# Turning token rows back behind the cross output products, with 32 KB down rows and block turns on VectorE

## The chip, the cores and the metric

The kernel runs on one core of one Trainium2 chip. The metric is device time in microseconds (us) from launch to end, the median over several runs. A profiled execution gives every instruction's start and length, counted from the start of the span.

## The reference

One decoder layer in fp32 for 256 prompt tokens and 8 sample tokens, D = 2048: a mixing block (dilated window attention and pooled channels), a cross attention, and a mixture of experts. Each adds to the residual rows. The change lies in the last part and at its border:

```python
xp = xp + _cross(...)                       # ends with o @ w_co
h = _rms(x, norm_g).reshape(N, D)
experts, gates = _route(h, ...)             # top 1 of 4 groups, then top 2 of 8 experts
a = jax.nn.silu(xe @ w_e_gate[e])           # xe: the rows of the tokens of expert e
b = xe @ w_e_up[e]
y = (a * b) @ w_e_down[e]                   # added to the tokens' rows, times their gates
```

There are 32 experts, each with gate and up weights of 2048 x 512 and down weights of 512 x 2048, 12.6 MB together.

## The kernel before

The program is written out by hand for each engine, with semaphores between them; each engine runs its own list in order. SP issues the weight loads, ScalarE copies and evaluates functions (and issues DMAs that copy the old caches to the outputs), VectorE does the rest of the elementwise work, GpSimd issues small loads. Activations stand turned, channels on partitions: `xT` is [128, 16 tiles, 264 tokens].

**The cross output.** PE makes 16 output tiles of 264 tokens (L1032, 4 products each). VectorE adds each to `xT` (L1867). Two tiles later PE adds that tile's part of the router logits (`route`, L1012). Behind tiles 5, 9 and 13 and behind the last, `rows_back(j)` (L1016) turns four tiles of `xT` back to token rows by PE's transpose (L1023) and, for the sample tokens, by products with the identity (L1025). ScalarE copies each bank twice, into `xn` (rows for the experts, L1486) and into `x3` (residual rows, L1489). The last group runs behind the logits; 14 warm-up products with the identity follow (`keep_busy`, L1057), until VectorE has chosen each token's experts. Two products give each pair its position in its expert (`pos`, L1063, L1064). VectorE then makes `pick`, a matrix of zeros and scales that gathers up to 32 tokens of an expert.

**An expert's pass.** `gather(i)` (L1079) multiplies `pick` with `xn` into bank 0, as 4 x 32 partitions of 512 channels. ScalarE copies it (L1513), PE turns it (`turn_rows`, L1087), VectorE scales it into `XT` (L2023). Gate and up are done in two halves of 8 channel tiles (L1150); the weights of a half lie in one slot of a ring, and the slot is refilled when `gu_used` says that PE is through. ScalarE takes the exponential (L1522), VectorE four operations (L2057 to L2063) to the hidden block, PE turns it (L1160), ScalarE copies it (L1524). PE turns the gates (`turn_gates`, L1095) and multiplies by the down weights (L1182) out of the third slot. `combine` (L1103) adds an expert's results to the tokens one expert later, VectorE adds them to `x3` (L2033, L2030). All of gather, row turns and combine for the next and last expert lie between these steps. More than 32 tokens of an expert go to overflow blocks: VectorE counts them (`blocks_over`, `slots_over`) with one product of PE between (L1189). Before the first expert that product and VectorE's reading of it stand ahead of the gate and up products.

**Loads.** SP issues, per expert, half 0 when half 0 of the expert before is used, half 1 likewise, and down when the down products of the expert before are done:

```python
for half in range(2):
    sp.wait_ge(gu_used[half], i)
    gate_up(i, e, half)          # 128 partitions x 16 KB for gate, the same for up: rows 16p + 8*half ...
sp.wait_ge(dn_used, i)
down(i, e)                       # 4 rows of 8 KB in each partition: rows p, p+128, p+256, p+384
```

Expert 0's second half waits for the end of the cross output (its slot holds `w_co`, L525). Expert 1's weights come in quarters as expert 0 frees them (L528 to L530); expert 1's down rows lie elsewhere (L517). The last expert's last loads are cut into quarters too.

## Time and profile before

| | |
|---|---|
| runs, median (lowest to highest) | 1549.89 us (1549.20 to 1556.62), 3 runs |
| profiled execution, its time | 1553.96 us |
| its span | 1552.1 us |
| PE busy | 1255.0 us, 81% |
| VectorE, ScalarE busy | 500.3 us (32%), 194.7 us (13%) |
| moved by DMA | 608.85 MB, mean 392 GB/s |
| mean granted clock of TensorE | 0.931 |

Times in the rows are microseconds from the start of the span. A matmul in fp32 shows as more than one entry, so a count can be twice the number of instructions in the program. The number in brackets at a row's end is the idle time of the engine before it and what ended it. "DMA" in a slice or window is the mean busy share of 16 DMA engines. The granted clock is a share of 2.4 GHz: 1.00 is 2.4 GHz and 0.50 is 1.2 GHz.

### The profile page before, as it was taken

The numbers are of one execution on the slowest core, as the hardware profiler recorded it, in microseconds if no ns is written. First come the engines' busy times: TensorE is split into PE (matmuls) and PEld (weight loads), VectorE is DVE, ScalarE is ACT, GpSimd is POOL, SyncE is SP. The second block draws the span as 40 slices with busy tenths as digits, with TensorE's granted clock in tenths as the row PEclk, the third lists the DMA queues.
The fourth block names the chain that finished last, engine by engine and source line by source line (L and its number), as shares of the span: only waits on it lengthen the run. The fifth ranks groups of instructions, "written<-read, shape, count | busy, mean of one in ns | idle before, by whom it ended". The sixth has DMA issues, their size and how long they took to land.

```text
span 1552.1 us, 23601 instructions
## 1 busy us (share of the span) xinstructions
PE 1255.0 (81%) x10109; PEld 654.6 (42%) x10109; DVE 500.3 (32%) x1043; ACT 194.7 (13%) x466; POOL 59.6 (4%) x111
## 2 busy tenths in 40 slices
PE   7999999998998999877776766766776776776676
PEld 4444467765877766322222222222222222222222
DVE  2301155740103224333323323323323323332333
ACT  3200113311111233000000000000000000000000
POOL 2000022221000000000000000000000000000000
PEclk9999999999999999898989988988999899898998
DMA  9999999999999998899999999999999999999997
GB/s 352 312 375 365 356 327 391 359 319 388 383 392 350 316 409 291 336 424 425 427 427 424 429 427 423 428 427 425 427 427 425 427 427 425 426 427 426 424 428 292
DMA packets 114606, 608.85 MB, mean 392 GB/s; under 512 B 11262, under 2 KB 14485, under 8 KB 79849
## 3 DMA queue, kind: packets, MB, share of 16 engines
q1 hardware_dynamic: 72603, 479.04, 74.9%
q10 hardware_dynamic: 34550, 100.80, 17.8%
q0 software_dynamic: 7408, 28.37, 5.1%
q8 instruction: 34, 0.56, 0.1%
q14 instruction: 11, 0.09, 0.0%
HBM read 603.16 MB, written 106.18 MB: 457 GB/s over the span
## 4 chain that ended last, share of the span: by engine, by line
DMA 52%; PE 44%; DVE 2%; issue 1%; SPq 1%; ACT 0%; DVEq 0%; ACTq 0%
DMA ring<-in_w_e_up_dram 45%; PE pb L1150 11%; PE pb L660 9%; PE pb L905 6%; PE pb L746 4%; DMA ring<-in_w_out_dram 2%; DMA ring<-in_w_in_dram 2%; DMA ring<-in_w_cq_dram 2%; PE pb L1032 2%; PE pb L923 2%; PE pb L688 2%; PE pb L666 1%; SPq L490 1%; PE pb L1182 1%; PE pb L1012 1%
## 5 line engine op out<-in xcount | busy, mean ns | idle before, releaser
L1150 PE MATMUL pb<-ring,xT 128*32 128x256 f32 x4096 | 312.6, 472 | 194.0 <-DMA ring<-in_w_e_up_dram 191.5
L1150 PEld LDWEIGHTS pb<-ring,xT 128*32 128x32 f32 x4096 | 154.8, 134 | 374.9 <-DMA ring<-in_w_e_up_dram 236.1
L2033 DVE TENSOR_TENSOR Z<-pb,Z 128x512 f32<-128x512 f32 x248 | 153.7, 683 | 357.9 <-PE pb L1103 357.9
L660 PE MATMUL pb<-ring,hreg 128*128 128x512 f32 (+1 forms) x320 | 125.3, 551 | 0.0
L1182 PE MATMUL pb<-ring,xT 128*32 128x512 f32 x960 | 110.9, 603 | 0.0
L1103 PE MATMUL pb<-xT 32*128 32x512 f32 x744 | 102.9, 623 | 0.0
L1079 PE MATMUL pb<-Z,xT 128*32 128x512 f32 (+1 forms) x768 | 94.9, 608 | 0.0
L660 PEld LDWEIGHTS pb<-ring,hreg 128*128 128x128 f32 x320 | 60.3, 190 | 61.8 <-issue 60.2
L905 PE MATMUL pb<-hreg,ring 128*128 128x264 f32 x320 | 78.0, 401 | 4.7 <-DMA ring<-in_w_out_dram 4.7
L746 PE MATMUL pb<-hreg,ring 128*128 128x264 f32 x320 | 75.3, 395 | 2.1 <-DMA ring<-in_w_in_dram 2.1
L1522 ACT ACTIVATE xT<-pb 128x128 f32<-128x128 f32 x32 | 8.9, 277 | 523.0 <-PE pb L1150 523.0
L905 PEld LDWEIGHTS pb<-hreg,ring 128*128 128x128 f32 x320 | 62.2, 199 | 15.7 <-DMA ring<-in_w_out_dram 5.2
L746 PEld LDWEIGHTS pb<-hreg,ring 128*128 128x128 f32 x320 | 61.2, 193 | 14.5 <-DMA ring<-in_w_in_dram 2.5
L2030 DVE TENSOR_TENSOR Z<-pb,Z 128x512 f32<-128x512 f32 x31 | 21.4, 692 | 98.9 <-PE pb L1103 98.9
L1182 PEld LDWEIGHTS pb<-ring,xT 128*32 128x32 f32 x960 | 28.5, 111 | 55.8 <-issue 55.2
L2057 DVE TENSOR_SCALAR xT<-xT 128x128 f32<-128x128 f32 x32 | 7.3, 227 | 137.3 <-ACT xT L1522 137.3
L905 PE MATMUL pb<-Z,ring 128*128 128x264 f32 x192 | 45.3, 386 | 0.0
L1160 PE MATMUL pb<-ident,xT 128*128 128x128 f32 x32 | 10.5, 329 | 39.9 <-DVE xT L2063 39.9
L1786 DVE TENSOR_TENSOR xT<-pb,xT 128x264 f32<-128x264 f32 x16 | 6.9, 432 | 104.7 <-PE pb L905 104.7
L1087 PE MATMUL pb<-ident,xT 128*128 128x128 f32 x128 | 20.1, 280 | 25.3 <-ACT xT L1513 25.3
L1079 PEld LDWEIGHTS pb<-Z,xT 128*32 128x32 f32 (+1 forms) x768 | 18.4, 108 | 51.3 <-issue 47.5
L905 PEld LDWEIGHTS pb<-Z,ring 128*128 128x128 f32 x192 | 36.5, 190 | 6.2
(337 smaller groups left out, 1135.8 us busy)
## 6 DMA issues: line engine op xcount, KB each, us to landing
ring<-in_w_e_gate_dram SPq DMA_DIRECT2D x61, 2048.0 KB, 19.0
ring<-in_w_e_up_dram SPq DMA_DIRECT2D x61, 2048.0 KB, 23.5
ring<-in_w_e_down_dram SPq DMA_DIRECT2D x30, 4096.0 KB, 22.0
out_win_k_sample_dram<-in_cache_win_k_dram ACTq DMA_DIRECT2D x24, 1536.0 KB, 14.1
out_win_v_sample_dram<-in_cache_win_v_dram ACTq DMA_DIRECT2D x24, 1536.0 KB, 15.1
ring<-in_w_in_dram SPq DMA_DIRECT2D x7, 4096.0 KB, 29.2
ring<-in_w_out_dram SPq DMA_DIRECT2D x4, 4096.0 KB, 34.3
out_win_k_sample_dram<-in_cache_win_k_dram ACTq DMA_DIRECT2D x8, 1488.0 KB, 15.8
```

What stands on the lines that cost most here:

```text
L660: last = mm(bk[:, 0:n], xt[:, k, tile * P:tile * P + P], w[:, k, 0:n], start=(k == 0), stop=(k == KT - 1))
L688: last = mm(bk[:, :], hmT[:, k, tile * P:tile * P + P], wk(CK)[:, k, :], start=(k == 0), stop=(k == KT - 1))
L746: last = mm(bk[:, 0:TOK], w[:, k, :], hT[:, k, :], start=(k == 0), stop=(k == KT - 1))
L905: last = mm(bk[:, 0:TOK], w[:, k, :], mix(k), start=(i == 0), stop=(i == KT - 1))
L923: last = mm(bk[:, 0:TOK], wk(CQ)[:, k, XD * h:XD * h + XD], xT[:, k, :], start=(k == 0), stop=(k == KT - 1))
L1032: last = mm(pb[o % 4][:, 0:TOK], wo[:, h, P * o:P * o + P], oT[:, h, :], start=(h == 0), stop=(h == XH - 1))
L1079: last = mm(pb[0][32 * c:32 * c + 32, :], pick[0:n, t, :], xn[0:n, t, 512 * c:512 * c + 512], start=(t == 0), stop=(t == 2))
L1103: last = mm(out, GT[r, cols], yo[r, :], start=True, stop=True)
L1150: last = mm(pb[1][32 * c:32 * c + 32, 0:256], XT[:, k % 4, 32 * (k // 4):32 * (k // 4) + 32], w[:, :, k8, P * c:P * c + P], start=(k == 0) ...
L1182: last = mm(pb[3][32 * c:32 * c + 32, :], aT[:, 32 * f:32 * f + 32], w[f][:, 512 * c:512 * c + 512], start=(f == 0), stop=(f == 3))
L2030: last = V.tensor_tensor(x3s, banks[0][:, :], x3s, ALU.add)
L2033: last = V.tensor_tensor(d, banks[c][:, :], d, ALU.add)
```

## The change

1. `rows_back` leaves the loop over the 16 output tiles. Unit u turns four tiles for one half of the prompt tokens, by products with the identity in place of PE's transpose; `sample_rows_back(j)` does the sample tokens. Unit 0 stands between the last two router products, the others behind the logits, in place of the 14 warm-up products. ScalarE copies each unit once, unpermuted, into `xn`; the residual rows are copied from `xn` later (`rows_kept`), before expert 1.
2. Down weights: partition p takes rows 4p to 4p + 3, one run of 32 KB. The hidden block is turned so that its columns follow the same order.
3. The gathered rows and the hidden block are turned by VectorE in blocks of 32 x 32, straight out of PSUM for the rows. The PE turns, and ScalarE's copies behind them, go.
4. The overflow product moves behind expert 0's first half, ten warm-up products stand ahead of expert 0, the order of VectorE's work around it changes, and PE's order inside an expert: gather and gate turns no longer wait for the hidden block. The routing scratch moves from `xT` to `s_in`.

```diff
+            def rows_back(u):
+                j, t = u // 2, u % 2
+                if u >= 4:
+                    pe.wait_ge(xn_ready, u - 3)
+                for i in range(4):
+                    last = mm(ROWS[u % 4][:, P * i:P * i + P], xT[:, 4 * j + i, P * t:P * t + P], ident[:], start=True, stop=True)
+                last.then_inc(back_filled, 1)
+            def sample_rows_back(j):
+                for i in range(4):
+                    last = mm(pb[7][32 * j:32 * j + NB, P * i:P * i + P], xT[:, 4 * j + i, SEQ:TOK], ident[:], start=True, stop=True)
+                last.then_inc(sample_filled, 1)
...
-                if o >= 5 and o % 4 == 1:
-                    rows_back((o - 5) // 4)
             route(KT - 2)
+            rows_back(0)
             route(KT - 1)
...
-            rows_back(3)
+            rows_back(1)
+            sample_rows_back(0)
+            for j in range(1, 4):
+                rows_back(2 * j)
+                rows_back(2 * j + 1)
+                sample_rows_back(j)
...
-            keep_busy(14)
             pe.wait_ge(pairs_ready, 1)
...
             def gather(i):
                 pe.wait_ge(pick_ready, i + 1)
                 if not (isinstance(i, int) and i == 0):
-                    pe.wait_ge(xt_ready, i)
+                    pe.wait_ge(xe_turned, i)
                 for t in range(3):
                     n = P if t < 2 else NB
+                    if t == 1 and not (isinstance(i, int) and i < 2):
+                        pe.wait_ge(y_added, 3 * i - 4)
...
                     last.then_inc(gu_used[half], 1)
+                    if first and half == 0:
+                        pe.wait_ge(over_cols_ready, 1)
+                        mm(pb[3][:, 0:NE], ones[0:NE, :], over_cols, start=True, stop=True).then_inc(over_filled, 1)
...
-                pe.wait_ge(hid_ready, i + 1)
-                nc.tensor.transpose(pb[2][:, 0:P], hid, ident[:]).then_inc(hidT_filled, 1)
                 if not last_of_all:
                     gather(i + 1)
                     if not first:
-                        pe.wait_ge(y_added, 3 * i - 1)
-                    turn_rows(i + 1)
-                    if not first:
                         combine_in_turn(i, 2)
+                if not first:
+                    pe.wait_ge(gt_ready, i)
+                turn_gates(i)
                 pe.wait_ge(hidT_ready, i + 1)
-                turn_gates(i)
...
             gather(0)
-            turn_rows(0)
-            pe.wait_ge(over_cols_ready, 1)
-            mm(pb[1][:, 0:NE], ones[0:NE, :], over_cols, start=True, stop=True).then_inc(over_filled, 1)
-            pe.wait_ge(over_done, 1)
+            keep_busy(10)
             expert(0)
+            pe.wait_ge(back_copied, 3)
             expert(1)
...
-                sp.dma_start(slot2.rearrange("p (k n) -> p k n", k=4), src.rearrange("(k p) n -> p k n", p=P))\
+                sp.dma_start(slot2, src.rearrange("(p k) n -> p (k n)", k=4))\
...
+            def rows_kept():
+                for j in range(4):
+                    last = copy(x3s[32 * j:32 * j + NB, :], pb[7][32 * j:32 * j + NB, :])
+                last.then_inc(back_copied, 1)
+                act.wait_ge(xn_ready, 12)
+                for t in range(2):
+                    copy(x3[:, t, :], xn[:, t, :]).then_inc(back_copied, 1)
...
             def rows_in(i):
-                dve.wait_ge(xt_filled, i + 1)
-                V.tensor_tensor(XT.rearrange("p j (c s) -> p j c s", c=4), pb[0][:, :].rearrange("p (j c s) -> p j c s", j=4, c=4),
-                                gE[:].rearrange("p (c j) -> p j c", j=4).unsqueeze(3).to_broadcast([P, 4, 4, 32]),
+                dve.wait_ge(xe_filled, i + 1)
+                V.transpose(xe.rearrange("p (k s) -> p k s", k=KT), pb[0][:, :].rearrange("p (q k) -> p k q", k=KT))\
+                    .then_inc(xe_turned, 1)
+                dve.wait_ge(xe_turned, i + 1)
+                V.tensor_tensor(XT, xe.rearrange("p (k s) -> p k s", k=KT), gE[:].unsqueeze(2).to_broadcast([P, KT, BLK]),
                                 ALU.mult).then_inc(xt_ready, 1)
...
+                dve.wait_ge(hid_ready, i + 1)
+                V.transpose(aT.rearrange("p (f s) -> p f s", f=4), hid.rearrange("p (q f) -> p f q", f=4)).then_inc(hidT_ready, 1)
...
             choose(0)
+            rows_in(0)
             weights_of_pairs()
             blocks_over()
-            rows_in(0)
             slots_over()
```

PE's order, from output tile 12 of the cross output to the position products, before (`pb` are the PSUM banks, `wr` the router weights, `LT` lies in `wr`; a count is of instructions):

```order
L1023 MATMUL pb<-ident,xT 128x128 x8
L1023 MATMUL pb<-ident,xT 8x128 x4
L1025 MATMUL pb<-ident,xT 8x128 x4
L1032 MATMUL pb<-hreg,ring 128x264 x4
L1012 MATMUL pb<-xT,wr 36x264
...
L1012 MATMUL pb<-xT,wr 36x264 x3
L1044 MATMUL pb<-ones,Z 128x1 x2
...
L1057 MATMUL pb<-ident 128x128 x14
L1063 MATMUL pb<-xT,ones 128x128
```

and with the change:

```order
L1038 MATMUL pb<-hreg,ring 128x264 x4
L1015 MATMUL pb<-xT,wr 36x264 x2
L1025 MATMUL pb<-ident,xT 128x128 x4
L1015 MATMUL pb<-xT,wr 36x264
L1049 MATMUL pb<-ones,Z 128x1 x2
...
L1031 MATMUL pb<-ident,xT 8x128 x4
L1025 MATMUL pb<-ident,xT 128x128 x8
...
L1071 MATMUL pb<-s_in,ones 128x128
```

The turns have left the tile loop; behind it 32 row products and 16 sample products (in units of 4) stand where one group of turns and 14 warm-up products stood.

PE's order around expert 0, from the gather to its down products, before:

```order
L1079 MATMUL pb<-Z,xT 32x512 x12
L1087 MATMUL pb<-ident,xT 128x128 x4
L1189 MATMUL pb<-xT,ones 128x32
L1150 MATMUL pb<-ring,xT 32x256 x64
L1160 MATMUL pb<-ident,xT 128x128
...
L1095 MATMUL pb<-ident,xT 128x128 x2
...
L1182 MATMUL pb<-ring,xT 32x512 x16
```

and with the change:

```order
L1067 MATMUL pb<-ident 128x128 x9
L1088 MATMUL pb<-Z,xT 32x512 x12
L1067 MATMUL pb<-ident 128x128 x10
L1152 MATMUL pb<-ring,xT 32x256 x32
L1159 MATMUL pb<-xT,ones 128x32
...
L1097 MATMUL pb<-ident,xT 128x128 x2
...
L1185 MATMUL pb<-ring,xT 32x512 x16
```

The overflow product (L1189, now L1159) has moved from ahead of gate and up to between their halves, and no turn of rows or of the hidden block is left on PE.

VectorE's order in the same place, with the change (before, the block turn was not there and the scaling by `gE` stood behind the last of these rows):

```order
L2010 TENSOR_SCALAR slots<-slots 128x6
L2021 STREAM_TRANSPOSE xT<-pb 128x512
L2024 TENSOR_TENSOR xT<-xT,gE 128x512
L1956 TENSOR_REDUCE s_in<-s_in 128x3
...
L1968 SCALAR_TENSOR_TENSOR xT<-xT 128x32 x7
...
L1971 TENSOR_SCALAR xT<-tri,xT 32x32
```

The weights of the pairs and the overflow count now come behind the block turn, so behind the gather.

## Rows read from the trace of the kernel before

**Rows 1.** The page's 40 equal slices: GB/s that the DMA engines moved.
```profile
GB/s 352 312 375 365 356 327 391 359 319 388 383 392 350 316 409 291 336 424 425 427 427 424 429 427 423 428 427 425 427 427 425 427 427 425 426 427 426 424 428 292
```
**Rows 2.** Chain that ended last, in order of time: start us, us, what.
```profile
690.64 5.17 PE pb L1150 x64
...
1487.68 5.39 PE pb L1150 x64
```
**Rows 3.** Windows: length, busy us of PE, PEld, DVE, ACT, POOL; clock, DMA, GB/s.
```profile
619.00:625.00 6.00, 5.44 (x54) 2.54 (x57) 5.04 (x19) 0.00 (x0) 0.00 (x0) 0.50 0.26 76
645.00:649.00 4.00, 4.00 (x68) 1.89 (x64) 0.62 (x2) 0.00 (x0) 0.00 (x0) 1.00 0.34 72
```
**Rows 4.** Timeline, SP's issues around experts 0 and 1: start us, us, engine, line.
```profile
623.50 0.33 SPq L499 DMA_DIRECT2D ring<-in_w_e_gate_dram  x1
...
647.46 0.35 SPq L490 DMA_DIRECT2D ring<-in_w_e_gate_dram  x1
```
**Rows 5.** Timeline, PE from the cross output's end to expert 0.
```profile
593.71 2.05 PE L1032 MATMUL pb<-hreg,ring 128*128 128x264 f32 x8
596.26 1.53 PE L1023 MATMUL pb<-ident,xT 128*128 128x128 f32 x12
597.72 1.04 PE L1025 MATMUL pb<-ident,xT 128*8 128x128 f32 x8
598.68 2.05 PE L1032 MATMUL pb<-hreg,ring 128*128 128x264 f32 x8
...
601.23 2.05 PE L1032 MATMUL pb<-hreg,ring 128*128 128x264 f32 x8
...
608.09 3.39 PE L1057 MATMUL pb<-ident 128*128 128x128 f32 x28
611.32 0.47 PE L1063 MATMUL pb<-xT,ones 128*128 128x128 f32 x2
...
613.95 2.91 PE L1079 MATMUL pb<-Z,xT 128*32 128x512 f32 x24
...
619.80 9.84 PE L1150 MATMUL pb<-ring,xT 128*32 128x256 f32 x128 [0.56 <-DVEq L1981]
```
**Rows 6.** Timeline, ScalarE: first copy of a bank of token rows.
```profile
606.35 0.58 ACT L1486 COPY Z<-pb 128x512 f32<-128x512 f32 x1 [0.35 <-PE pb L1023]
```
**Rows 7.** Timeline, VectorE from the pair weights to the pick of expert 1.
```profile
614.89 0.16 DVE L1958 TENSOR_REDUCE xT<-xT 128x3 f32<-128x12 f32 x1
...
618.48 0.67 DVE L2023 TENSOR_TENSOR xT<-pb,gE 128x512 f32<-128x512 f32 x1
...
619.27 0.19 DVE L1979 TENSOR_SCALAR xT<-pb 128x32 f32<-128x32 f32 x1
...
625.62 0.26 DVE L2011 TENSOR_TENSOR xT<-xT,st 128x96 f32<-128x96 f32 x1
```
**Rows 8.** Timeline, PE: second gather, down of expert 0, first half of expert 1.
```profile
632.20 4.58 PE L1079 MATMUL pb<-Z,xT 128*32 128x512 f32 x24
...
638.45 5.34 PE L1182 MATMUL pb<-ring,xT 128*32 128x512 f32 x32
...
643.60 3.64 PE L1150 MATMUL pb<-ring,xT 128*32 128x256 f32 x64
```
**Rows 9.** Timeline, the last expert: results, hidden block, down.
```profile
1531.91 2.11 PE L1103 MATMUL pb<-xT 32*128 32x512 f32 x16
...
1533.93 0.29 DVE L2063 TENSOR_TENSOR xT<-pb,xT 128x128 f32<-128x128 f32 x1
...
1535.48 3.66 PE L1129 MATMUL pb<-ring,xT 128*32 128x512 f32 x24
```
**Rows 10.** Timeline, PE: second half of an expert in the loop.
```profile
700.44 5.33 PE L1150 MATMUL pb<-ring,xT 128*32 128x256 f32 x64 [3.62 <-DMA ring<-in_w_e_up_dram]
```
**Rows 11.** DMA queues in 30 to 34 us, w_cv alone: packets, MB, share.
```profile
q1 hardware_dynamic: 54, 1.77, 102.6%
```
**Rows 12.** The page's DMA issues: count, KB each, us to landing.
```profile
ring<-in_w_e_down_dram SPq DMA_DIRECT2D x30, 4096.0 KB, 22.0
```

More of the change, by code:

```diff
@@ L300, in hybrid_decoder_layer @@
         rt2 = xfree[:, 3528:4224]
+        pairs, before = s_flat[:, 408:504], s_flat[:, 504:632]
+        group_exp, second_exp = s_flat[:, 686:698], s_flat[:, 698:701]
         over_cols = rt2[0:NE, 480:480 + NE]
@@ L1014, in route @@
                     last.then_inc(logits_filled, 1)
-            def rows_back(j):
-                for t in range(3):
-                    n = P if t < 2 else NB
-                    if j:
-                        pe.wait_ge(back_copied, 3 * j - 2 + t)
-                    for i in range(4):
-                        last = turn(pb[5 + t][0:n, P * i:P * i + P], xT[:, 4 * j + i, P * t:P * t + n], ident[:])
-                    for i in range(4 if t == 2 and j else 0):
-                        last = mm(pb[7][32 * j:32 * j + NB, P * i:P * i + P], xT[:, 4 * j + i, SEQ:TOK], ident[:], start=True, stop=True)
-                    last.then_inc(back_filled, 1)
+            def rows_back(u):
[9 more added lines that the diff above has]
+                last.then_inc(sample_filled, 1)
             for o in range(KT):
@@ L1081, in gather @@
                 last.then_inc(xe_filled, 1)
-            def turn_rows(i):
-                pe.wait_ge(xe_ready, i + 1)
-                for j in range(4):
-                    last = nc.tensor.transpose(pb[0][:, P * j:P * j + P], xe[:, P * j:P * j + P], ident[:])
-                last.then_inc(xt_filled, 1)
             def turn_gates(i):
@@ L1497, in _ @@
                     cache_part()
-                if o >= 5 and o % 4 == 1:
-                    rows_back((o - 5) // 4)
             act.wait_ge(logits_filled, 1)
@@ L1502, in _ @@
             roots(st[:, 3:6], st[:, 6:9])
[L1503 removed]
+            for u in range(8):
+                rows_back(u)
+            for j in range(4):
+                sample_rows_back(j)
             assert parts == 8 * NB, parts
             act.wait_ge(exp_in, 1)
[L1506 removed]
+            nc.scalar.activation(group_exp, group_exp, ACT.Exp).then_inc(exp_out, 1)
             act.wait_ge(exp_in, 2)
[L1508 to L1513 removed]
+            nc.scalar.activation(second_exp, second_exp, ACT.Exp).then_inc(exp_out, 1)
+            rows_kept()
             def block_out(i):
@@ L1928, in _ @@
             m1, m2 = best[:, :, 0:1], best[:, :, 1:2]
-            pairs, before = R(0, NE), rt[:, 96:224]
+            pairs = R(408, NE, s_flat)
             link(TT(pairs, oh1, oh2, ALU.add))
```

69 lines of the change are left out of this document (27 added, 42 removed).

## The prediction, on record before the change was run

> **What bounds the kernel now.** I read the page's 40 slices first, then the chain of waits, the windows, and the timelines of the two places where the chain leaves the DMA. A slice is 38.8 us. From slice 18 on (about 660 us) nearly every slice moves 423 to 429 GB/s [rows 1]: the expert loop streams weights without a pause. The chain shows the beat: the first half of an expert's gate and up weights lets PE start at 690.64, and 27 experts later at 1487.68 [rows 2], so one expert takes 797.04 / 27 = 29.52 us. Nothing that only makes PE, VectorE or ScalarE quicker inside this loop can show. Three things can: the bytes' own pace, the moment at which the unbroken stream begins, and the tail behind the last byte.
>
> The stream begins late. DMA was 0.26 busy in 619 to 625 and 0.34 busy in 645 to 649 [rows 3]. In the first gap the queue waits for a free quarter of the ring, issued at 623.50, when expert 0 has used it. In the second it waits for expert 2's first half, issued at 647.46, when expert 1 has used that half [rows 4]. From there to the end it is bytes. So the quantity to follow is the time of that last issue.
>
> **The end of the cross output.** A turn of one block is one PE pass and a product with the identity two: 12 turns appear as x12, 4 products as x8 [rows 5]. Passes took 3.39 / 28 = 0.121 us in the warm-up products and 1.04 / 8 = 0.130 us in the sample products [rows 5]. Before, the loop over 16 output tiles held 3 x 12 turns and 2 x 4 products, 52 passes. With one group of 20 passes a tile takes 598.68 - 593.71 = 4.97 us, without it 601.23 - 598.68 = 2.55 [rows 5]; that is 2.42 per 20 passes and about 6.3 us for 52. They leave the loop, so the second half of expert 0's weights is issued about 6.3 us sooner.
>
> But the routing does not come sooner. Between the loop's end and the position products at 611.32 [rows 5] PE had 20 turning passes and 28 warm-up passes. It now has 8 row units of 4 products and 4 sample units of 4 products, 96 passes: 48 more, 5.8 to 6.2 us. The position products move from 611.32 to about 611.1. I cost this part at nothing: what was taken out ahead of them comes back ahead of them. ScalarE must copy 12 units before the first gather may start; at 0.58 us each [rows 6] the last row copy ends near 610.7 and four sample copies near 613.0. The nine warm-up products keep the gather 2.63 us behind the position products as before (613.95 - 611.32), at 613.7, so 0.7 us of cover is left; beyond it each late us would be paid once.
>
> **The first two experts.** The gather ends at 613.7 + 2.91 = 616.6 [rows 5]. Then 20 passes of warm-up run to 619.0, while VectorE turns the 128x512 block and scales it. The trace has no block turn; the nearest row is the 128x512 operation out of PSUM at 0.67 us [rows 7], so I take 0.67 for each of the two, done near 618.2. Bounds: 0.3 (the row of a 128x128 operation [rows 9]) and 1.5 for the turn; both end by 619.1. So expert 0 starts near 619.1, against 619.80 before.
>
> It starts warm, which is the gain here. Before, PE had only short pieces with pauses between 616.86 and 619.80, the granted clock was 0.50, the 1.2 GHz level, in 619 to 625 [rows 3], and expert 0's 128 passes took 9.84 us [rows 5]; 64 such passes took 3.64 us in expert 1 [rows 8]. Now the first quarter is free at 619.1 + 1.8 = 620.9 instead of 623.50, the half at 622.7.
>
> Then VectorE decides. Weights of pairs and overflow counting were done under the gather; now they follow the block turn. They took from 614.89 to 618.48 [rows 7], so they end near 621.8, in time for the overflow product, which PE now issues behind the half at 622.7. But from the reading of that product (619.27) to the end of the next pick (625.62 + 0.26) VectorE needed 6.6 us [rows 7], so the pick for expert 1 comes at 623.3 + 6.6 = 629.9, while gate and up end at 626.6. PE idles 3.3 us. Gather: 2.91 [rows 5] or, as before behind an idle of 2.3 us (629.64 to 632.20), 4.58 [rows 8]. Gate turns: 3 passes, 0.4, I take 0.6. Down: 5.34 as in the slow row [rows 8], 3.4 by the ratio of the two gathers. The turned hidden block is no limit: gate to hidden took 1534.22 - 1531.91 = 2.3 us in the tail [rows 9], its VectorE part ends near 632.4. Expert 1 so starts between 636.8 and 640.4, against 643.60. The idle of 3.3 us is longer than the 2.3 us that stood before the slow gather, so I take a value nearer the slow end, 639.4: **4.2 us** sooner (3.2 to 6.8). The issue at 647.46 moves with it, to 643.3. The quarters of expert 1, 8.39 MB at 427 GB/s = 19.6 us behind an issue at 620.9, are through by 640.6 plus the delay to the first byte, so they do not hold it back. ScalarE's copies into the residual rows (4 x 0.58, and two of 2048 columns, about 4 x 0.58 each) end near 622, long before expert 1 waits for them.
>
> **The longer rows.** PE waits for each half, and half 1 follows half 0 by 700.44 - 690.64 = 9.80 us [rows 2, 10]. An expert is two halves of 16 KB rows and a down load of 8 KB rows, so down took 29.52 - 19.60 = 9.92. Per DMA engine that is 16 packets against 32: 0.12 / 16 = 7.5 ns each. With 32 KB rows there are 8, and 24 x 7.5 ns = 0.18 us go. A second price: the w_cv load is already made of 32 KB rows; 54 packets took 1.026 x 16 x 4 us, 1.216 us each [rows 11], 8 of them 9.73 us, 0.19 less than 9.92. The two agree. There are 30 full down loads [rows 12], 29 of them (experts 2 to 30) in the unbroken stream: **5.4 us**. Bounds: 0, and 0.25 each (7.2).
>
> The Trainium skill ("DMA: Bandwidth & Descriptors", "Why small descriptors are slow (HBM only)") states a fixed overhead of about 3 cycles per packet; with the 850 MHz of its section "Where 436 GB/s comes from" my estimate is 3.5 ns, 24 x 29 of which are 2.5 us, and the sum would be 2.9 us smaller. The rows give twice that per packet, so I go by the rows.
>
> **The loop and the tail.** Inside the loop turns of rows and of the hidden block leave PE and ScalarE, and two block turns (0.67 and 0.29) join VectorE. The gather now stops after its first third until VectorE has added the results of two experts back. All of it lies under PE's wait for weights, 3.62 us at one half alone [rows 10]. If that cover went, each us over would cost 29 us. In the tail the gate turns came behind the hidden block's turn: PE was free at 1531.91 + 2.11 = 1534.02, the hidden block was ready at 1533.93 + 0.29 = 1534.22, and down began at 1535.48 [rows 9]. Now the gate turns run meanwhile, and down can begin near 1534.65: **0.8 us** (0, if the last weights are late, to 0.8).
>
> **Sum.** 4.2 + 5.4 + 0.8 = 10.4 us. The profiled execution took 1553.96 us, which makes 1543.6. It stands 4.1 us over the median of the runs shown, 1549.89, and I carry the difference over: 1539.5 us, 0.67% less.
>
> **The rivals.** *The row length buys nothing*, because the engines' pace is not set by packets, or a 32 KB row is cut up. For: the stream already runs near one figure in every slice. Against: the packets of w_cv, and the 0.12 us between down and a half. 4.2 + 0.8 = 5.0 us, 1544.9. Chance 0.09. With the smaller price per packet that the skill's sentence gives, 7.5 us, 1542.4: chance 0.05.
>
> *The first experts gain nothing*: the clock falls in spite of the warm-up, or VectorE's longer list costs all that the warm start gives. For: pick for expert 1 is late by 3.3 us. Against: PE has no pause from the loop to expert 0. 5.4 + 0.8 = 6.2 us, 1543.7. Chance 0.12.
>
> *Slower: the longer rows read worse.* Sixteen engines then walk rows that start 32 KB apart. It decides from 9.92 + 5.0 / 29 = 10.09 us for a down load on. Priced at 391 GB/s, a slice of an earlier stage with its engines as busy [rows 1], a load takes 10.73 us: 29 x 0.81 = 23.5 us more, less 5.0, 1568.4. Against: the gate and up halves already start 32 KB apart in HBM and ran at 4.19 MB / 9.80 us = 428 GB/s. Chance 0.06. The skill's same page, "Latency and other measured facts", warns of slow copies when rows lie a large power of two apart; its figures begin at 512 KB, and the halves here show no such loss at 32 KB.
>
> **How the numbers follow.** All three terms as forecast: 0.68. About 0.5% (7.7 us, 1542.1) is what a measurement of this kernel can tell from no change. The forecast case spans 8.4 to 14.6 us and is faster throughout; the three small-gain rivals (0.26) lie within 0.5%, though some of the second may still pass it. Faster 0.70, same 0.24, slower 0.06. The range runs from the forecast's far end, 1534.5 with some room, to the rival without the row gain: 1534 to 1545. Outside are the slower rival and mishaps, under 0.2.
>
> **What would show it.** Right: a beat of 29.33 us; position products near 611 in spite of an expert 0 load issued near 597; granted clock 1.00 through expert 0's gate and up; PE idle about 3 us before the second gather; expert 2's first half issued near 643. Wrong: a beat of 29.5 (no row gain) or above (worse reads); expert 0 at half clock, or expert 1 starting past 642.

## The result, and the profile after

| | before | changed |
|---|---|---|
| median (runs) | 1551.42 us (20) | 1544.56 us (20) |
| lowest to highest | 1548.09 to 1556.62 us | 1540.65 to 1553.67 us |
| profiled execution; its span | 1553.96; 1552.1 us | 1548.9; 1547.1 us |
| mean granted clock in it | 0.931 | 0.886 |

The ratio is 0.9959 with an interval of 0.9946 to 0.9972: 0.41%, or 6.4 us (4.3 to 8.4), where 10.4 us were forecast. 1544.56 us lies inside the range that was given, near its upper end, and the gain lies under the 0.5% from which the forecast counted it as faster, though the interval is clear of no change. The forecast time, 1539.5 us, is 5.1 us too low: 3.5 of that are missing gain (10.4 against 6.9 between these medians), and 1.5 stand in the starting point, because the median of 20 runs before lies that much over the 1549.89 us of three.

PE's timeline in the changed kernel, from the position products to the second half of expert 3 (start us, us, engine, line, tiles, count, idle before and what ended it); it answers to [rows 5, 8, 10]:

```profile
561.35 5.58 PE L1038 MATMUL pb<-hreg,ring 128*128 128x264 f32 x24 [0.49 <-issue]
...
614.43 0.49 PE L1071 MATMUL pb<-s_in,ones 128*128 128x128 f32 x2
...
622.36 3.66 PE L1152 MATMUL pb<-ring,xT 128*32 128x256 f32 x64
...
633.06 2.92 PE L1088 MATMUL pb<-Z,xT 128*32 128x512 f32 x24 [3.11 <-DVE xT L2009]
...
639.89 3.64 PE L1152 MATMUL pb<-ring,xT 128*32 128x256 f32 x64
...
655.12 2.27 PE L1088 MATMUL pb<-Z,xT 128*32 128x512 f32 x12 [3.03 <-DVE Z L2033]
...
700.11 5.13 PE L1152 MATMUL pb<-ring,xT 128*32 128x256 f32 x60 [3.55 <-DMA ring<-in_w_e_up_dram]
```

The first row is the start of the cross output loop, which I use as zero from here on, because what lies ahead of it scatters: in 15 profiles it began between 554.0 and 564.3, and the five of kernels built on the kernel before average 559.0, the ten built on the changed one 559.6. No cost of the change shows ahead of it. Behind that zero the position products come at 53.1 (52.8 before [rows 5]), expert 0 at 61.0, expert 1 at 78.5 (85.1 before), and half 1 of expert 3 lands at 138.8 (141.9 before).

The windows around expert 0, which answer to [rows 3] (us; PE, PEld, DVE, ACT, POOL busy; clock; DMA share; GB/s):

```profile
619.00:622.00 3.00, 3.00 (x28) 2.16 (x27) 1.83 (x5) 2.95 (x4) 0.00 (x0) 1.00 0.00 0
622.00:625.00 3.00, 3.00 (x56) 1.85 (x59) 2.52 (x15) 2.14 (x2) 0.00 (x0) 1.00 0.02 5
```

In this profile PE has no pause and the granted clock stays at 1.00, the 2.4 GHz level, where it was 0.50. Of VectorE's new operations, the 128x512 block turn took 0.72 us and the scaling 0.69 (0.67 taken for each):

```profile
620.07 0.72 DVE L2021 STREAM_TRANSPOSE xT<-pb 128x512 f32<-128x512 f32 x1 [1.94 <-PE pb L1088]
620.82 0.69 DVE L2024 TENSOR_TENSOR xT<-xT,gE 128x512 f32<-128x512 f32 x1
```

At the other end, PE's timeline from half 1 of expert 30 to the last expert, first changed, then before:

```profile
1491.20 5.77 PE L1152 MATMUL pb<-ring,xT 128*32 128x256 f32 x64 [5.06 <-DMA ring<-in_w_e_up_dram]
...
1507.08 3.64 PE L1185 MATMUL pb<-ring,xT 128*32 128x512 f32 x32
1515.35 3.87 PE L1152 MATMUL pb<-ring,xT 128*32 128x256 f32 x36 [4.62 <-issue]
1521.11 1.92 PE L1152 MATMUL pb<-ring,xT 128*32 128x256 f32 x28 [1.89 <-issue]
```

```profile
1497.47 3.66 PE L1150 MATMUL pb<-ring,xT 128*32 128x256 f32 x64 [3.37 <-DMA ring<-in_w_e_up_dram]
...
1517.98 3.59 PE L1150 MATMUL pb<-ring,xT 128*32 128x256 f32 x27 [4.89 <-DMA ring<-in_w_e_up_dram]
1523.51 3.80 PE L1150 MATMUL pb<-ring,xT 128*32 128x256 f32 x37 [1.94 <-issue]
```

The beat is (1491.20 - 700.11) / 27 = 29.30 us (29.52 before, 29.33 forecast). But from the landing of expert 30's half 1 to the span's end the changed kernel takes 55.9 us, where before took 54.6: PE stands for 4.62 us at the branch to the last expert and for 1.89 more within its first products, on "issue", that is, on nothing that the profile shows.

### The profile page after: what moved, and what is told of

It is laid out like the page before. It is cut to its first block, busy times and chain, and to the rows that moved or that the text cites. A ratio compares the mean times of both kernels' runs of the same rounds, so it can differ in the third digit from the quotient of the medians.

```text
span 1547.1 us, 23248 instructions
## 1 busy us (share of the span) xinstructions
PE 1287.2 (83%) x9965; PEld 636.1 (41%) x9965; DVE 535.3 (35%) x1107; ACT 168.1 (11%) x396; POOL 59.6 (4%) x111
## 4 chain that ended last, share of the span: by engine, by line
DMA 51%; PE 45%; DVE 1%; issue 1%; SPq 1%; ACT 0%; ACTq 0%; DVEq 0%
DMA ring<-in_w_e_up_dram 43%; PE pb L1152 11%; PE pb L663 9%; PE pb L908 6%; PE pb L749 4%; DMA ring<-in_w_out_dram 2%; DMA ring<-in_w_in_dram 2%; DMA ring<-in_w_cq_dram 2%; PE pb L1038 2%; PE pb L926 2%; PE pb L691 2%; PE pb L669 1%; SPq L493 1%; PE pb L1185 1%; PE pb L1015 1%
## 5 line engine op out<-in xcount | busy, mean ns | idle before, releaser
L1152 PE MATMUL pb<-ring,xT 128*32 128x256 f32 x4096 | 282.0, 436 | 126.6 <-DMA ring<-in_w_e_up_dram 120.1
L1152 PEld LDWEIGHTS pb<-ring,xT 128*32 128x32 f32 x4096 | 141.9, 125 | 287.1 <-DMA ring<-in_w_e_up_dram 157.9
L1088 PE MATMUL pb<-Z,xT 128*32 128x512 f32 (+1 forms) x768 | 137.8, 811 | 94.7 <-DVE Z L2033 91.6
L1105 PE MATMUL pb<-xT 32*128 32x512 f32 x744 | 169.3, 752 | 0.0
L1185 PE MATMUL pb<-ring,xT 128*32 128x512 f32 x960 | 139.2, 732 | 0.0
L1185 PEld LDWEIGHTS pb<-ring,xT 128*32 128x32 f32 x960 | 32.4, 131 | 80.2 <-issue 79.5
L1105 PEld LDWEIGHTS pb<-xT 32*128 32x128 f32 x744 | 30.5, 154 | 67.0 <-issue 67.0
L1527 ACT COPY xT<-pb 128x264 f32<-128x264 f32 x32 | 12.1, 378 | 315.5 <-PE pb L1097 315.5
L926 PE MATMUL pb<-xT,ring 128*128 128x264 f32 x128 | 31.2, 405 | 10.2 <-DVE ring L1795 8.3
```

Of the source, the lines that this page charges most:

```text
L926: last = mm(bk[:, 0:TOK], wk(CQ)[:, k, XD * h:XD * h + XD], xT[:, k, :], start=(k == 0), stop=(k == KT - 1))
L1088: last = mm(pb[0][32 * c:32 * c + 32, :], pick[0:n, t, :], xn[0:n, t, 512 * c:512 * c + 512], start=(t == 0), stop=(t == 2))
L1105: last = mm(out, GT[r, cols], yo[r, :], start=True, stop=True)
L1152: last = mm(pb[1][32 * c:32 * c + 32, 0:256], XT[:, k, :], w[:, :, k8, P * c:P * c + P], start=(k == 0), stop=(k == KT - 1))
L1185: last = mm(pb[3][32 * c:32 * c + 32, :], aT[:, 32 * f:32 * f + 32], w[f][:, 512 * c:512 * c + 512], start=(f == 0), stop=(f == 3))
```

## The experiments

Two theories at first. **A**: the forecast gain is there, and is lost again at two waits: the gather's new wait for VectorE's additions, and the pause at the branch. **B/C**: those are covered or scatter, and a term of the sum is smaller than taken. All medians, with the ratio to the kernel before measured beside it:

| kernel | median us (runs) | ratio, interval |
|---|---|---|
| e0 changed again | 1546.77 (12) | 0.9963, 0.9943 to 0.9983 |
| e1 whole gather | 1545.37 (12) | 0.9958, 0.9940 to 0.9976 |
| e2 branch early | 1543.12 (7) | 0.9940, 0.9914 to 0.9965 |
| e3 8 KB rows | 1554.37 (12) | 1.0006, 0.9986 to 1.0026 |
| b1, b2 before again | 1554.60, 1550.64 (1 each) | |
| e4 row turns | 1540.08 (6) | 0.9939, 0.9921 to 0.9958 |
| e5 joined | 1539.36 (6) | 0.9933, 0.9914 to 0.9952 |
| e6 before kept busy | 1546.40 (12) | 0.9958, 0.9938 to 0.9979 |
| e7 changed not kept busy | 1544.93 (12) | 0.9955, 0.9939 to 0.9971 |
| e8 turns, branch, gather | 1538.07 (6) | 0.9905, 0.9880 to 0.9929 |
| e9 before shifted | 1548.70 (12) | 0.9972, 0.9951 to 0.9992 |
| e10 changed shifted | 1547.09 (12) | 0.9974, 0.9957 to 0.9991 |

And the landmarks of one profile of each, in us behind its loop start (worked out from PE's timelines; "tail" is from the landing of expert 30's half 1 to the end):

| profile | expert 1 begins | half 1 of expert 3 | half 1 of expert 30 | end | tail |
|---|---|---|---|---|---|
| before | 85.1 | 141.9 | 939.0 | 993.6 | 54.6 |
| b1 | 85.1 | 142.0 | 938.9 | 993.6 | 54.7 |
| b2 | 80.1 | 137.1 | 934.2 | 990.5 | 56.3 |
| e6 | 81.7 | 138.5 | 935.6 | 987.3 | 51.8 |
| e9 | 80.4 | 139.3 | 936.3 | 989.1 | 52.8 |
| changed | 78.5 | 138.8 | 929.9 | 985.8 | 55.9 |
| e0 | 80.1 | 137.7 | 928.6 | 983.5 | 54.8 |
| e7 | 79.4 | 136.8 | 927.6 | 981.9 | 54.3 |
| e10 | 78.5 | 136.7 | 927.9 | 986.4 | 58.5 |
| e3 | 82.9 | 140.9 | 938.0 | 992.5 | 54.5 |
| e1 | 80.3 | 136.8 | 928.0 | 982.0 | 53.9 |
| e2 | 79.9 | 137.5 | (no wait) | 981.1 | |
| e4 | 76.3 | 134.4 | 925.5 | 978.7 | 53.2 |
| e5 | 79.5 | 136.0 | 927.0 | 978.3 | 51.3 |
| e8 | 79.6 | 136.1 | 927.2 | 978.5 | 51.3 |

**e0, the changed kernel again.**

> The changed kernel once more, as the yardstick of this call. Its ratio to the kernel before should fall in 0.9946 to 0.9972. In its profile PE should stop 3.0 us within the gather of expert 2 (waiting for VectorE's additions), the DMA should have a gap near 663 to 672, and PE should stand 4.6 us ahead of the last expert's first half. If the cross output loop again begins 2.8 us later than before's 558.5, the changed code costs that ahead of the loop; if it begins within 1 us of it, the profiled run's late start was scatter.

The loop began at 564.25, later still: scatter. The gather stopped for 3.46 us and the branch for 4.23, but the DMA gap near 663 to 672 was not there (0.96 to 1.02 in the windows). So a gap as wide as that belonged to the one profiled run. Expert 1 began at 80.1, for the clock fell behind PE's idle of 3.12 us and the second gather ran slow:

```profile
635.96 4.49 PE L1088 MATMUL pb<-Z,xT 128*32 128x512 f32 x24 [3.12 <-DVE xT L2009]
```

It took 2.9 us in three of the ten profiles built on the changed kernel and 3.9 to 5.7 in the other seven.

**e1, the gather runs through.** Its sample rows come second, and only its last product waits:

```diff
-                for t in range(3):
+                for t in (0, 2, 1):
...
-                    if t == 1 and not (isinstance(i, int) and i < 2):
-                        pe.wait_ge(y_added, 3 * i - 4)
                     for c in range(4):
+                        if t == 1 and c == 3 and not (isinstance(i, int) and i < 2):
+                            pe.wait_ge(y_added, 3 * i - 4)
```

> The gather runs through before PE waits for VectorE's additions (11 of its 12 products ahead of the wait, one behind it). Theory A, that the stall in the gather gave half of the first experts' gain back: the DMA gap of 663 to 672 shrinks from 2.9 us to under 1.5, PE ends expert 30's down about 2.5 us sooner so that less of the pause ahead of the last expert shows, and the time falls by 3 to 6 us against the changed kernel (ratio to before near 0.993). Theory B, that the stall lies under the wait for weights as the prediction said: time within 1 us of the changed kernel. Theory C, that the shortfall is scatter or lies ahead of the expert loop: the gap stays as it is.

The page's group of the gather shows what went: 94.7 us of idle time ahead of it in the changed kernel, then 35.5 in this one, and the mean clock rose from 0.886 to 0.929.

```profile
L1088 PE MATMUL pb<-Z,xT 128*32 128x512 f32 (+1 forms) x768 | 137.8, 811 | 94.7 <-DVE Z L2033 91.6
```

```profile
L1088 PE MATMUL pb<-Z,xT 128*32 128x512 f32 (+1 forms) x768 | 133.0, 612 | 35.5 <-DVE Z L2033 32.4
```

Half 1 of expert 3 lands 0.8 us sooner than in e0, the end comes 1.5 us sooner, and the intervals of the two kernels overlap almost wholly. Theory A's 3 to 6 us do not show. From expert 3 on the 59 us less idle time buy nothing, because the loop waits for bytes: the beat is 29.30 us with and without them. What the stop, the gather's wait for VectorE's additions, does cost lies ahead of that. SP issues expert 2's first half here, changed and then e1:

```profile
643.74 0.35 SPq L493 DMA_DIRECT2D ring<-in_w_e_gate_dram  x1
```

```profile
643.28 0.35 SPq L493 DMA_DIRECT2D ring<-in_w_e_gate_dram  x1
```

From this issue to the landing of half 1 of expert 3 it takes 52.7 us in e1, and 52.6 in e5 and e8, which have no stop or the same short one. The six other profiles with 32 KB rows, all with the stop, take 53.5 to 56.4 (56.4 changed, 53.7 in e0); before, b1 and b2, without the stop and with 8 KB rows, take 53.0 to 53.1. So by these profiles the stop costs 1 to 2 us once, behind that issue, and 3.7 in the profiled run; the medians do not separate it.

**e2, the branch one expert earlier** on PE:

```diff
-            with pe.Fori(2, NE - 1) as i:
+            with pe.Fori(2, NE - 2) as i:
                 expert(i)
...
             with pe.If(n_over > 0):
+                expert(NE - 2)
...
             with pe.Else():
+                expert(NE - 2)
                 expert(NE - 1, last_of_all=True)
```

> On PE, the branch between the overflow case and the last expert stands one expert earlier: expert 30 is written out in both arms, instead of being the loop's last pass. Theory A, that the 4.6 us ahead of the last expert are the price of the branch, hidden before under the wait for weights and uncovered now: the pause appears ahead of expert 30, where PE then waits less for that expert's second half (5.1 us before it), the last expert's first half starts within 1 us of its landing, and the time falls by 3 to 4.6 us (ratio to before near 0.993). Rival: the pause belongs to the last expert's own code and is found there again: no gain, or a loss of 1 to 2 us for one more expert of code that isn't in the loop.

The pause went with the branch, ahead of expert 30, and neither pause is left in the last expert:

```profile
1479.34 6.52 PE L1152 MATMUL pb<-ring,xT 128*32 128x256 f32 x64 [3.24 <-issue]
...
1507.43 3.63 PE L1152 MATMUL pb<-ring,xT 128*32 128x256 f32 x64
```

The end lies 2.3 us ahead of e0's and the median 3.6 under it. By the medians alone this isn't separated from e0; with e5 and e8 below, in which the branch stands as early and whose tails are 51.3 us, it is shown that the first pause belongs to the branch. The tails with the branch in its old place are 53.2 to 55.9 us in e4, e1, e7, e0 and the changed kernel, so the pauses cost some 2 to 5 us at the end.

**e3, 8 KB rows** with the changed mapping:

```diff
-                sp.dma_start(slot2, src.rearrange("(p k) n -> p (k n)", k=4))\
-                    .then_inc(dn_landed, 16)
+                for f in range(4):
+                    sp.dma_start(slot2[:, D * f:D * f + D], src.rearrange("(p k) n -> p k n", k=4)[:, f])\
+                        .then_inc(dn_landed, 16)
```

> The same mapping of rows, but each down load in four DMAs with 8 KB rows, so the change without its second part. If the longer rows are worth what the beat says, the beat goes from 29.30 back to 29.5 us and the time rises by about 6 us against the changed kernel (ratio to before near 1.000, between 0.998 and 1.002). If the row length buys nothing and the beat shortened for another reason, the beat stays at 29.3 and the time within 1 us of the changed kernel's.

The second halves of experts 3 and 30:

```profile
703.72 6.05 PE L1153 MATMUL pb<-ring,xT 128*32 128x256 f32 x64 [5.05 <-DMA ring<-in_w_e_up_dram]
...
1500.84 3.66 PE L1153 MATMUL pb<-ring,xT 128*32 128x256 f32 x64 [1.77 <-DMA ring<-in_w_e_up_dram]
```

797.12 / 27 = 29.52 us, the beat of before, and the ratio is 1.0006. Every profile with 8 KB rows has a beat of 29.52 (before, b1, b2, e3, e6, e9), every one with 32 KB rows in which it can be read 29.29 to 29.30. The row term is shown: from expert 3 to 30 the 27 passes take 797.0 us before and 791.1 changed, 5.9 us less, 0.22 each. It goes with the size of the rows and not with their order in memory, for e3 reads its 8 KB rows in another order than before and has the same beat. And the packets themselves show it: in the loop's traces one of 8 KB takes 314 ns and one of 32 KB 1218, so four small ones take 38 ns longer than a large one, 0.30 us over a load, of which 0.22 reach the beat.

But e3 has everything else of the change, and no gain is left for it: by its interval the rest is worth at most 2.2 us, where 5.0 were forecast. So it was the first experts' term that had to be looked at. (In e3's own profile the second gather took 5.50 us and expert 1 began late, at 82.9.)

**b1 and b2, the kernel before again.**

> The kernel before, profiled again. Its cross output loop began at 558.51 and its last instruction ended 993.6 us later. Five profiles of kernels that share the changed kernel's first part put the loop's start between 554.0 and 564.3. If the scatter of the runs lies ahead of that loop, this profile ends 992.5 to 994.5 us behind its own loop start, whatever that is, and the changed kernel's saving behind the loop start is 8 to 10 us in each pair. If instead the stretch behind the loop start varies by 2 us or more in one kernel, the saving read from single profiles is not worth more than the medians.

> As for the run ahead of it: a third profile of the kernel before. Loop start between 551 and 565 us by either theory. If the change costs something ahead of the loop, the starts of before stand lower as a group than 554.0 to 564.3 (mean 560.3 of five); if not, they fall among them.

b1 repeats the profile that I had. b2 does not. PE's timeline in b2, and the window in which the clock came back:

```profile
619.34 8.44 PE L1150 MATMUL pb<-ring,xT 128*32 128x256 f32 x128 [0.57 <-DVEq L1981]
...
634.93 3.64 PE L1182 MATMUL pb<-ring,xT 128*32 128x512 f32 x32
638.39 3.64 PE L1150 MATMUL pb<-ring,xT 128*32 128x256 f32 x64
```

```profile
622.00:625.00 3.00, 3.00 (x60) 1.66 (x56) 2.58 (x9) 0.00 (x0) 0.00 (x0) 0.98 0.43 115
```

The clock fell in 619 to 622 as in [rows 3], but came back in 622 to 625, where it was 0.50 in b1. Expert 0 took 8.44 us instead of 9.84, gather and down ran at 2.91 and 3.64 us instead of 4.58 and 5.34 [rows 8], and expert 1 began at 80.1, as in the changed kernel, which it does without any change. e9 repeats it (8.70 us, 80.4). **Theory D**: whether the kernel before loses the 5 us ahead of expert 1 is a matter of the run. How often stays open: two of the four profiles with this code up to expert 1 lose them (before and b1), two do not (b2 and e9). The runs' mean clocks do not say it either. Of the 86 runs of before whose clock is listed, the 39 at 0.932 or below average 4.4 us more than the 47 above; but the 20 runs of the changed kernel, divided the same way at 0.884, differ by 3.8, and its expert 0 was warm in both profiles. So such a split shows other scatter too.

**e6, before with PE kept busy** ahead of expert 0 (13 idle products):

```diff
             gather(0)
+            keep_busy(5)
             turn_rows(0)
+            keep_busy(3)
...
+            keep_busy(5)
             pe.wait_ge(over_done, 1)
```

> The kernel before, with 13 idle products filling PE's three pauses between the first gather and expert 0, and nothing else: the change's warm start of expert 0 alone. Theory D, that the clock ahead of expert 0 is a matter of the run in the kernel before (expert 0 took 9.84 and 9.81 us in two profiles and 8.44 in the third, where expert 1 began 80.1 us behind the loop start instead of 85.1): the granted clock stays at 1.00 through expert 0, expert 1 begins 79 to 81 us behind the loop start in this profile too, and of the runs fewer end late: the median falls by 0 to 3 us (ratio 0.998 to 1.000), much less than the 4.2 to 5 us of the profiled pair. Rival, that the first experts' term was sized rightly for all runs: the median falls by 4 us or more (ratio under 0.9975).

```profile
619.34 7.11 PE L1150 MATMUL pb<-ring,xT 128*32 128x256 f32 x128
```

Expert 0 is warm (down behind it was slow again, 5.34 us, so that expert 1 began at 81.7), half 1 of expert 3 lands at 138.5, 3.5 us ahead of the profile with the fallen clock and 1.4 behind b2. The ratio went by the rival, 0.9958. But 3 us of this profile's gain lie at the other end: its tail is 51.8 us, and there is no second pause among the last expert's first products, only a wait for bytes.

```profile
1512.37 6.63 PE L1150 MATMUL pb<-ring,xT 128*32 128x256 f32 x64 [4.20 <-DMA ring<-in_w_e_up_dram]
```

So either the idle products moved PE's code to a better place, or warmth reaches that far; e9 tells them apart.

**e9 and e10, the code shifted.** 13 idle products between expert 1 and the loop, in before and in the changed kernel:

```diff
             expert(1)
+            for _ in range(13):
+                mm(pb[1][:, 3 * P:4 * P], ident[:], ident[:], start=True, stop=True)
```

> The kernel before with the same 13 idle products at another place, between expert 1 and the loop, where PE waits for weights later on: everything behind them in PE's program stands as much further on as in the kernel that was kept busy, but expert 0 isn't warmed. Theory F, that the second pause of 1.9 us among the last expert's first products (behind 27 of its 64 in the kernel before) hangs on where PE's instructions lie: the last expert's first half runs without that pause, as in the kernel kept busy, the stretch from the landing of expert 30's second half to the end is 51 to 52.5 us (54.7 and 56.3 before), expert 1 still begins 80 or 85 us behind the loop start as the run has it, and the time falls by 2 to 4 us (ratio 0.9975 to 0.9985). Rival, that the warm start made the whole gain of the kernel kept busy (ratio 0.9958): the pause is there again, and the ratio is within 0.999 to 1.001.

> The changed kernel with 13 idle products at the same place. By theory F the second pause (1.89 us behind 36 products) goes and the stretch from the landing of expert 30's second half to the end falls from 54.3 to 55.9 us to 51 to 53; the time falls by 1.5 to 3 us (ratio 0.993 to 0.995). By the rival nothing changes (0.995 to 0.997). The first pause, 4.2 to 4.8 us at the branch, is expected to stay by both.

e9's tail is 52.8 us, with one pause of 2.64 us behind the first product, though its expert 0 isn't warmed. Its ratio of 0.9972 against e6's 0.9958 leaves some 2 us for the warmth, and the intervals overlap. e10's second pause is not gone but doubled, and stands elsewhere:

```profile
1510.63 1.83 PE L1152 MATMUL pb<-ring,xT 128*32 128x256 f32 x10 [4.30 <-issue]
1516.40 5.45 PE L1152 MATMUL pb<-ring,xT 128*32 128x256 f32 x54 [3.94 <-issue]
```

Its tail is 58.5 us. Its ratio, 0.9974, is no better than the changed kernel's, where theory F had forecast 0.993 to 0.995. Place and length of the second pause hang on where the code lies, in both directions: theory F's mechanism is shown, its forecast for e10 was wrong. Expert 0 is warm in the changed kernel and in e10 alike, so warmth does not decide it. What is fixed is the second pause's end: in the nine profiles that have both pauses it comes 5.4 to 5.8 us behind the end of the first (1516.40 - 1510.63 = 5.8 here, 1521.11 - 1515.35 = 5.8 in the changed kernel), though 10 products stand between them here, 27 in before, 36 in the changed kernel and 56 in e7. The fewer products stand in that stretch, the longer is the second pause.

**e7, the changed kernel without `keep_busy(10)`** ahead of expert 0.

> The changed kernel without the ten idle products ahead of expert 0, so that PE has a pause of 2.5 us there. If the warm start matters, the clock falls to 0.50 in expert 0 in this profile, its first half takes 5 to 7 us instead of 3.66, the free quarter is issued 1.5 to 3 us later behind the loop start, and the time rises by 1 to 3 us against the changed kernel (ratio 0.997 to 0.999). If it is covered by PE's wait of 3.1 us for the pick of expert 1, expert 1 begins within 1 us of 78.5 to 80.1 behind the loop start and the time stays.

```profile
616.56 5.35 PE L1152 MATMUL pb<-ring,xT 128*32 128x256 f32 x64 [1.56 <-DVE xT L2023]
...
628.95 2.91 PE L1088 MATMUL pb<-Z,xT 128*32 128x512 f32 x24 [3.11 <-DVE xT L2008]
```

The clock fell (0.69 in 619 to 622), yet expert 0 started 0.8 us sooner, the same wait of 3.1 us for the pick of expert 1 followed, and expert 1 began at 79.4. The ten products ahead of expert 0 buy nothing that these runs can tell.

**e4, row units by turns** again, one pass a block:

```diff
-                    last = mm(ROWS[u % 4][:, P * i:P * i + P], xT[:, 4 * j + i, P * t:P * t + P], ident[:], start=True, stop=True)
+                    last = turn(ROWS[u % 4][:, P * i:P * i + P], xT[:, 4 * j + i, P * t:P * t + P], ident[:])
```

> The eight row units are turned (one pass a block) again instead of multiplied by the identity (two passes); the rest of the change stays. Theory A, that the position products wait for PE's 96 passes and ScalarE's copies and not for the routing (its pairs were ready 5 us before the position products ran): PE has 32 passes (4.0 us) less ahead of them, so they come 3 to 4 us sooner behind the loop's start (at 612.7 - 561.4 - 3.5, near 49.6 against 53.1), and with them expert 0 and the issue of its free quarter; the time falls by 2 to 4 us against the changed kernel. Theory B, that the copies alone set the pace (two copies and a 1.47 us reply per pair): the position products come under 1.5 us sooner and the time stays within 1.5 us.

```profile
607.71 0.49 PE L1071 MATMUL pb<-s_in,ones 128*128 128x128 f32 x2
```

The position products come at 49.2 behind the loop start, 3.9 us sooner, and half 1 of expert 3 at 134.4, 3.3 sooner than e0's. Theory A holds: those products waited for PE's 96 passes, of which 32 are gone. The ratio, 0.9939, is not separated from the changed kernel's.

**e5 and e8, joined.** e5 has the row turns, the early branch, no stop in the gather, and down ahead of the sample results and the gate turns (only its last product waits for VectorE's additions); e8 has the row turns, the early branch and e1's gather.

```diff
+                if not first:
+                    combine_in_turn(i, 2)
+                    pe.wait_ge(gt_ready, i)
+                    turn_gates(i)
```

> The row turns of the run ahead of it, the branch one expert earlier, and in the loop the order gather (no stop), down products, then sample results and gate turns, so that PE waits for VectorE's additions only at the last of down's 16 products and down's place in the ring comes free sooner. Theory A: in the loop PE's granted clock is 1.00 in most windows, down of expert 1 ends about 22 us behind its first weights (27.1 in the profiled changed kernel), the pause at the branch is covered, and the gains add: 7 to 11 us under the changed kernel, 1534 to 1538 us, ratio to before 0.988 to 0.992. Theory B, that the stream sets everything from expert 3 on and only the earlier branch and expert 0 count: 4 to 6 us under the changed kernel, ratio near 0.993.

> Three edits together: row turns, the branch one expert earlier, the gather with one piece behind its wait (and down in its old place). By the stretches behind the loop start: half 1 of expert 30 lands 925.5 us behind it with row turns alone, and 51.3 us followed from there to the end with the branch covered; the sum is 977 against 983.5 of the changed kernel's second profile and 978.3 of the joined kernel. So 6 to 7 us under the changed kernel, near 1538 us, ratio to before 0.991 to 0.993; if the gains overlap, no better than the joined kernel (0.9933).

e8's pause at the branch lies ahead of expert 30, and the last expert waits for its bytes only:

```profile
1475.54 6.41 PE L1152 MATMUL pb<-ring,xT 128*32 128x256 f32 x64 [4.80 <-issue]
...
1503.53 1.08 PE L1152 MATMUL pb<-ring,xT 128*32 128x256 f32 x8 [4.73 <-DMA ring<-in_w_e_up_dram]
```

e8 has the lowest median, 1538.07 us, 14 us under before measured beside it, and its interval lies wholly under the changed kernel's; that of e5 and e4 overlaps with e8's. Putting down first (e5) gained nothing further.

## Why the prediction missed its size

- **What bounds the kernel** held: from expert 3 on the stream sets the beat, and 59 us less idle time inside the loop (e1) left it at 29.30 us.
- **The end of the cross output, at nothing**: held (53.1 against 52.8). That 3.9 us more were to be had by turns (e4) I had not seen: I compared passes with passes and did not ask whether the added ones stood on the path.
- **The longer rows**: mechanism and size held; 0.18 us a load were taken (5.4 over 29 loads), 0.22 measured (5.9 over the 27 from expert 3 to 30). By the Trainium skill's 3 cycles a packet ("DMA: Bandwidth & Descriptors", "Why small descriptors are slow (HBM only)"), my estimate was 2.5 us. The trace gives 0.22 us for 24 packets, 9 ns each against the estimated 3.5, and the measurement decides.
- **The first two experts: this is the step that failed**, in two places. Expert by expert the changed kernel did what was forecast: PE idled 3.11 us ahead of the second gather (3.3 forecast), and expert 2's first half was issued 82.4 us behind the loop start, and 84.0 in e0 (84.8 forecast).
  - *The path behind that issue.* "From there to the end it is bytes" and, of the gather's stop, "All of it lies under PE's wait for weights" did not hold in the loop's first passes. From the issue to the landing of half 1 of expert 3 the bytes need 53.0 to 53.1 us before; the changed kernel needed 56.4 and 53.7, and 52.7 with the stop nearly gone (e1). So 0.6 to 3.4 us were lost again. In the profiled run expert 1's quarters held PE for 1.63 us as well, which the forecast had ruled out.
  - *The starting point.* I priced the term against one execution ("Expert 1 so starts between 636.8 and 640.4, against 643.60"). In it and in b1 the issue came at 89.0 and 88.9, in b2, where the clock came back by itself, at 84.0, where e0 has it too. Averaged over three profiles before and two changed, the issue comes 4.1 us sooner and half 1 of expert 3 lands 2.1 sooner, against the 4.2 taken; against b2 alone it lands 1.7 and 0.6 later. And the execution's distance to the median ("It stands 4.1 us over the median of the runs shown, 1549.89, and I carry the difference over") was no neutral offset: 1.5 us of it came from the small number of runs, and what the clock cost in this execution can't be removed from a median run that didn't pay it. How much of the distance that is stays open.
- **The tail**: the gate turns did run meanwhile, and down began 0.17 us behind the hidden block. But the 0.8 us don't arrive: the tails of 55.9 and 54.8 us stand against 54.6, 54.7 and 56.3. The pause at the branch, which the prediction did not have, stands bare. Before, PE was through with expert 30 at 1509.44 + 3.64 = 1513.08, and the pause hid under the wait for the last expert's first half, whose landing is 1497.47 + 9.92 + 9.80 = 1517.19 by the beat, with PE starting at 1517.98. Changed, PE was through at 1507.08 + 3.64 = 1510.72, and the landing is 1491.20 + 9.70 + 9.80 = 1510.70, so that all 4.62 us show. The bytes come only 0.2 us sooner; it is PE that comes 3.9 us later behind half 1 (19.5 us in place of 15.6). Half 1 took 5.77 us in place of 3.66, at a granted clock of 0.50 in 1491 to 1494 where before had 1.00, and the gather stopped for 3.04 us behind it.

The rival *the first experts gain nothing* (a gain of 6.2 us) came nearest to the measured 6.4, by another cause than it named. *The row length buys nothing* lies nearer by its time (1544.9 us), but the beat refutes it, so that is luck. It is luck too that 1544.56 lies inside the range, whose upper end was set by that refuted rival.

Behind the loop start the averages of these profiles add up to 2.1 + 6.0 - 0.1 = 8.0 us, inside the measured 4.3 to 8.4 but near its upper end. The first experts' 2.1 rests on three profiles against two, in which either kernel scatters by 1 to 5 us; that it is well under 4.2 e3's interval says by itself.

## What to carry to other kernels

Take a second and a third profile of the kernel before you price a wait that hangs on the clock: if the profiled run stands off the median, ask first whether the distance is the loss that you are about to remove. Do not take a stream for unbroken from its first issue on: look whether the first passes behind it already wait for bytes. When a wait shrinks, by a shorter stream or by an engine that comes later, list every pause that it used to cover, the branch to the code behind a loop among them, and put that branch where PE waits anyway. And a packet has a price of its own even at 8 KB: rows four times as long gave 0.4% here, for nothing but an access pattern.

## What the runs showed of the hardware

The branch out of a loop to fresh code costs PE 3.2 to 4.8 us (4.62, 4.23, 4.30, 4.80, 3.24), and a second pause of up to 3.94 us may follow some products later. The Trainium skill ("Advanced Engine Details and Errata", "Control Flow Timing") has about 108 ns for a compare and branch; the trace shows some forty times that, so it isn't the jump itself. Blocks of instructions stand in the rows of the same DMA engines that carry the weights. In the changed kernel none lies between 700 and 1510 us, where PE runs its loop. These are the queues' rows in 1510.7 to 1515.3, the first pause, and then in 1518 to 1521, around the second:

```profile
q8 instruction: 1, 0.02, 1.5%
q14 instruction: 1, 0.01, 0.5%
...
q8 instruction: 1, 0.02, 2.3%
```

Narrower windows put the two blocks of q8 at 1512.6 to 1513.7 and 1518.6 to 1519.7. PE resumes at 1515.35 and 1521.11, so 1.6 and 1.4 us behind their ends. The other traces have the same: a block of q8 ends 1.5 to 1.6 us ahead of the end of each of the ten pauses at the branch that the rows put down to "issue", and 1.2 to 1.4 us ahead of the end of each of the nine second pauses. In e2 the block stands with the pause ahead of expert 30, and q8's is the only one there. That PE waits for these blocks fits every pause and every shift of the code, but no row names what ended one, and no run separates the branch from the loading of the value that it tests. Without the pauses the same tail took 51.3 us.

The granted clock after a fall isn't the same in every run of one kernel on the same work: behind the same pauses it was 0.98 in 622 to 625 in b2 and 0.50 in b1, and expert 0's products took 8.44 and 9.81 us.
